# A decoder block on one core: order of the first loads, of the router's steps, and the semaphores of the expert weights

### What is the reference?

```python
h = rmsnorm(x, mix_norm)
z_lru, z_gate, z_sgu, z_merge = split(h @ w_in)          # 1024 x 6144
xa  = causal_depthwise_conv(z_lru, conv_w, conv_b)
y_a = rg_lru(xa, ...) * gelu(z_gate)                      # gated linear recurrence
y_b = spatial_gating(gelu(z_sgu), ...)                    # chunks of 128 tokens
merged = sigmoid(m_a) * y_a + sigmoid(m_b) * y_b
x = x + merged @ w_out
t = rmsnorm(x, ffn_norm)
g_prob = softmax(t @ w_rg + b_rg);  g_top, g_idx = top_k(g_prob, 1)
e_prob = softmax((t @ w_re + b_re)[group g_idx]);  e_top, e_idx = top_k(e_prob, 2)
gate = g_top * e_top / sum(e_top)
x = x + sum over the two experts e of a token: gate * ((silu(t @ w1[e]) * (t @ w3[e])) @ w2[e])
x = x + sigmoid(rmsnorm(x, ple_norm) @ ple_gate_w) * (p @ ple_up_w)
out = rmsnorm(x, final_norm)
```

### What does the change do?

The sqrt table is loaded ahead of x. Of the parameter vectors only `mix_norm` is loaded between the chunks of x and transposed first; the others, and the spatial weights, are requested after the first five weight units, and transposed after unit 0. The loads of `wa` and `wi` wait for the transposes of x. Units 0 to 3 go row block by row block and wait for each part of hT by itself. In the router, all four transposes go ahead of the router matmuls, whose chunks have a bank each; the counting takes five matmuls over several chunks at once; tables of positions keep their layout by expert and are read with a stride; the expert weights of the tokens (softmax) are computed after the second `select`; the first two gathers read the index table directly; the second index sum goes ahead of the first transposes of rows. The loads of w1 and w3 of a slot share one semaphore, and those of w2 one.

```diff
-        MM = table("MM", [NC, E], F32R)
+        MM = table("MM", [NC + 1, E], F32R)
...
-        posr = table("posr", [PAIRS, NC, 2])
-        dstr = table("dstr", [PAIRS, NC, 2])
+        posr = table("posr", [NC, E])
+        dstr = table("dstr", [NC, E])
...
-        pair_loaded = [[sem(f"pair_loaded{s}{i}") for i in range(6)] for s in range(3)]
+        w13_loaded, w2_loaded = ([sem(f"{n}_loaded{s}") for s in range(3)] for n in ("w13", "w2"))
...
-                    sp.dma_start(w13[s][e][:, m, :, :], src).then_inc(pair_loaded[s][i], 16)
+                    sp.dma_start(w13[s][e][:, m, :, :], src).then_inc(w13_loaded[s], 16)
...
-                    sp.dma_start(w2[s][:, e, :, :], src).then_inc(pair_loaded[s][i], 16)
-            for c in range(NC):
-                sp.dma_start(x[:, c, :], A["x"][0, c * P:(c + 1) * P, :]).then_inc(x_loaded[c], 16)
-            for name in PAR_INPUTS:
+                    sp.dma_start(w2[s][:, e, :, :], src).then_inc(w2_loaded[s], 16)
+            def load_par(name, loaded):
...
+            for c in range(NC):
+                sp.dma_start(x[:, c, :], A["x"][0, c * P:(c + 1) * P, :]).then_inc(x_loaded[c], 16)
+                if c == 1:
+                    load_par("mix_norm", mix_loaded)
...
                 if n == RING - 1:
+                    for name in PAR_INPUTS[1:]:
+                        load_par(name, par_loaded)
+                    sp.dma_start(ws_raw[:], A["sgu_ws"][0].rearrange("g t s -> t g s")).then_inc(ws_loaded, 16)
...
-            for s in started:
-                pool.sem_inc(s, START)
+            nc.gpsimd.memset(stat[:, 0:1], EPS).then_inc(eps_ready, 1)
             nc.gpsimd.memset(ident[:], 0.0).then_inc(zeroed, 1)
-            nc.gpsimd.memset(ones[:], 1.0).then_inc(ones_ready, 1)
-            nc.gpsimd.memset(stat[:, 0:1], EPS).then_inc(eps_ready, 1)
             pool.wait_ge(zeroed, 1)
...
+            for s in started:
+                pool.sem_inc(s, START)
+            nc.gpsimd.memset(ones[:], 1.0).then_inc(ones_ready, 1)
...
+            pool.wait_ge(x_T, NC)
...
+            nc.gpsimd.memset(MM[:, NC, :].bitcast(F32), 0.0).then_inc(tables_ready, 1)
+            nc.gpsimd.iota(iota_row[:], [[1, CAP]], base=1, channel_multiplier=0,
...
-            def gather():
+            def gather(tokens):
                 pool.indirect_dma_start(out=rows_sb[:].rearrange("p k n -> p (k n)"), out_offset=None, in_=n2_rows[:, :],
-                                        in_offset=bass.IndirectOffsetOnAxis(ap=src_st[:, 0:1], axis=0),
+                                        in_offset=bass.IndirectOffsetOnAxis(ap=tokens, axis=0),
                                         bounds_check=last_token, oob_is_err=False).then_inc(rows_loaded, 16)
...
-                nc.gpsimd.tensor_copy(src_st[:], tok_idx[:, g:g + 1]).then_inc(src_staged, 1)
-                pool.wait_ge(src_staged, g + 1)
                 if g == 0:
                     pool.wait_ge(rows_cleared, 1)
                 else:
                     pool.wait_ge(rows_T, g)
-                gather()
+                gather(tok_idx[:, g:g + 1])
...
-                pool.wait_ge(src_staged, g + 3)
+                pool.wait_ge(src_staged, g + 1)
                 pool.wait_ge(rows_T, g + 2)
                 pool.sem_inc(pool_passed, 1)
-                gather()
+                gather(src_st[:, 0:1])
...
+            act.wait_ge(eps_ready, 1)
+            nc.scalar.activation(stat[:, 1:2], stat[:, 0:1], ACT.Sqrt).then_inc(root_loaded, 1)
             for c in range(NC):
                 act.wait_ge(x_loaded[c], 16)
...
+            act.wait_ge(par_ready, 2)
             nc.scalar.activation(sp_t[:, 0, :], lam, ACT.Abs).then_inc(softplus_abs, 1)
...
-                if c == 2:
+                if c == 0:
                     dve.wait_ge(par_T, 1)
-                    nc.vector.tensor_copy(par[:, 0:N_RAW, :].rearrange("p a b -> p (a b)"),
-                                          bank[7][:, 0:N_RAW * NB]).then_inc(par_ready, 1)
+                    nc.vector.tensor_copy(par[:, pi["mix_norm"], :], bank[7][:, 0:NB]).then_inc(par_ready, 1)
...
-            for n in range(1, 4):
+            split_low(1, 2)
+            dve.wait_ge(par_T, 2)
+            nc.vector.tensor_copy(par[:, 1:N_RAW, :].rearrange("p a b -> p (a b)"),
+                                  bank[7][:, NB:N_RAW * NB]).then_inc(par_ready, 1)
+            for n in range(2, 4):
                 split_low(n, n + 1)
...
-            def second_norm(c):
+            def second_half(c):
+                dve.wait_ge(wout_done, c + 1)
+                xs = x[:, c, HALF:D]
+                tt(xs, xs, bank[4 + c][:], ALU.add).then_inc(x1_half, 1)
+            def router_input(c):
                 dve.wait_ge(x1_T, c + 1)
-                if c == 0:
-                    dve.wait_ge(router_loaded, 16 * 5)
-                    dve.wait_ge(tables_ready, 5)
-                    dve.wait_ge(ones_ready, 1)
-                    nc.vector.tensor_copy(upper_r[:], upper[:]).then_inc(counters_ready, 1)
-                    nc.vector.tensor_copy(ones_r[:], ones[:]).then_inc(counters_ready, 1)
...
+            def second_norm(c):
                 dve.wait_ge(std2_ready, c + 1)
...
+            def logits(c):
+                dve.wait_ge(router_done, c + 1)
+                stt(lg[:, c, :], bank[4 + c][:, 0:NR], stat[:, 32 + c:33 + c], b_r[:], ALU.mult,
+                    ALU.add).then_inc(logits_ready, 1)
...
                 for e in range(2):
                     rows = slice(e * CAP, (e + 1) * CAP)
                     ts(row_z[rows, 0:1], bank[4][rows, e:e + 1], 0.0, float(4 * T), ALU.is_equal, ALU.mult).then_inc(row_z_ready, 1)
+                for e in range(2):
+                    rows = slice(e * CAP, (e + 1) * CAP)
                     dve.wait_ge(row_z_ready, g * 2 + (e + 1))
                     stt(row_idx[rows, bass.ds(g, 1)], bank[4][rows, e:e + 1], -1.0, row_z[rows, 0:1],
                         ALU.add, ALU.add).then_inc(row_idx_ready, 1)
...
             def route():
                 red = nc.vector.tensor_reduce
-                dve.wait_ge(router_done, NC)
-                for c in range(NC):
-                    ins = stt(lg[:, c, :], bank[4][:, c * NR:(c + 1) * NR], stat[:, 32 + c:33 + c], b_r[:], ALU.mult, ALU.add)
-                    ins.then_inc(dve_chain, 1)
-                chain[0] += NC
-                dve.wait_ge(dve_chain, chain[0])
...
-                tt(t_g[:], gl, col[:, 0, :].unsqueeze(2).broadcast_to((P, NC, NG)), ALU.subtract).then_inc(group_shift, 1)
...
-                tt(col[:, 4, :], col[:, 3, :], col[:, 2, :], ALU.subtract).then_inc(second_shift, 1)
                 first_of(one2[:], t_e[:], col[:, 1, :], rank_row[:], es2[:], col[:, 3, :], EG)
-                for one, M in ((one1, M1), (one2, M2)):
-                    link(tt(M[:].rearrange("p c (g e) -> p c g e", g=NG), one_g[:].unsqueeze(3).broadcast_to((P, NC, NG, EG)),
-                            one[:].unsqueeze(2).broadcast_to((P, NC, NG, EG)), ALU.mult))
-                tt(MM[:], M1[:], M2[:], ALU.add).then_inc(masks_ready, 1)
-                dve.wait_ge(group_exp, 1)
...
+                link(tt(t_e[:], one1[:], one2[:], ALU.add))
+                by_expert = lambda w: w[:, 0:NC, :].rearrange("p c (g e) -> p c g e", g=NG)
+                of_group = one_g[:].unsqueeze(3).broadcast_to((P, NC, NG, EG))
+                tt(by_expert(MM), of_group, t_e[:].unsqueeze(2).broadcast_to((P, NC, NG, EG)), ALU.mult).then_inc(masks_ready, 1)
+                link(tt(by_expert(M2), of_group, one2[:].unsqueeze(2).broadcast_to((P, NC, NG, EG)), ALU.mult))
...
+                dve.wait_ge(masks_ready, 1)
+                masks = MM[:, 0:NC, :].bitcast(F32)
+                link(tt(prod[:], masks, tok_col[:].unsqueeze(2).broadcast_to((P, NC, E)), ALU.mult))
+                link(stt(dstr[:], M2[:], float(T), prod[:], ALU.mult, ALU.add))
+                stage_dst(0)
                 dve.wait_ge(pos_done, 1)
-                dve.wait_ge(masks_ready, 1)
-                link(stt(prod[:], bank[5][:, 0:NC * E].rearrange("p (c e) -> p c e", c=NC), 1.0, MM[:].bitcast(F32), ALU.add, ALU.mult))
-                by_pair = lambda w: w[:].rearrange("p c (i t) -> p c i t", t=2)
-                link(ts(posr[:].rearrange("p i c t -> p c i t"), by_pair(prod), -1.0, None, ALU.add))
-                link(tt(prod[:], MM[:].bitcast(F32), tok_col[:].unsqueeze(2).broadcast_to((P, NC, E)), ALU.mult))
-                link(stt(prod[:], M2[:], float(T), prod[:], ALU.mult, ALU.add))
-                link(nc.vector.tensor_copy(dstr[:].rearrange("p i c t -> p c i t"), by_pair(prod)))
-                select(0, 0)
+                link(stt(posr[:], bank[5][:, 0:NC * E].rearrange("p (c e) -> p c e", c=NC), 1.0, masks, ALU.add, ALU.mult))
+                stage_sel(0, iota_row)
...
-                link(nc.vector.tensor_copy(job_at_i[:], job_at[:]))
```

(176 more changed lines are left out.)

### What does the profiler show before the change?

How to read it: one execution, slowest core, us unless ns; L and a number is a source line. 1 busy time by engine, 2 the same in 40 slices (tenths; PEclk the granted TensorE clock), 3 DMA queues, 4 the chain that set the end, 5 groups by cost and what they waited for, 6 DMA issues and landing times.

```text
span 744.8 us, 9651 instructions
## 1 busy us (share of the span) xinstructions
PE 666.2 (89%) x3069; PEld 444.1 (60%) x3070; DVE 345.0 (46%) x625; ACT 282.5 (38%) x371; POOL 102.3 (14%) x146
## 2 busy tenths in 40 slices
PE   3799999999999999999827998999989897786995
PEld 3678787787787877888723333333333332235884
DVE  2551765656646656654372323323233232437554
ACT  4621466475584665732201211212112121226364
POOL 3000020220211202020010211212213111300000
PEclk9899999999999999999756999999999998999898
DMA  9323322222323324656852569889999999956002
GB/s 252 120 83 112 86 86 84 84 84 84 105 76 95 90 84 152 242 179 283 356 200 93 195 244 383 360 323 418 416 416 415 417 417 418 414 220 255 1 1 113
DMA packets 76161, 157.48 MB, mean 211 GB/s; under 512 B 6667, under 2 KB 49299, under 8 KB 67952
## 3 DMA queue, kind: packets, MB, share of 16 engines
q1 hardware_dynamic: 69584, 145.82, 52.3%
q0 software_dynamic: 5984, 9.35, 3.8%
q10 hardware_dynamic: 576, 2.10, 0.7%
HBM read 154.89 MB, written 14.16 MB: 227 GB/s over the span
## 4 chain that ended last, share of the span: by engine, by line
PE 68%; DMA 18%; issue 5%; DVE 3%; SPq 2%; ACT 2%; POOL 1%; POOLq 0%; DVEq 0%
PE bank L1124 16%; PE bank L1126 16%; PE bank L1125 16%; DMA rows_sb<-n_rows,src_st 11%; PE bank L1279 7%; PE bank L1296 4%; DMA w<-in_expert_w_dram 3%; PE bank L1261 3%; DMA raw<-in_w_in_dram 1%; DMA y_rows<-y_sb,dst_idx_st 1%; SPq L284 1%; ACT gate_hi L637 1%; DVE gT L979 1%; PE bank L1173 1%; PE bank L1179 1%
## 5 line engine op out<-in xcount | busy, mean ns | idle before, releaser
L1279 PE MATMUL bank<-w,gT 128*64 128x512 f32 x608 | 141.3, 619 | 10.5 <-DMA w<-in_expert_w_dram 7.7
L1124 PE MATMUL bank<-hT_hi,w_hi 128*128 128x512 f32 x320 | 128.7, 402 | 0.0
L1126 PE MATMUL bank<-hT_hi,w_lo 128*128 128x512 f32 x320 | 124.7, 390 | 0.0
L1125 PE MATMUL bank<-hT_lo,w_hi 128*128 128x512 f32 x320 | 124.5, 389 | 0.0
L1279 PEld LDWEIGHTS bank<-w,gT 128*64 128x64 f32 x608 | 46.6, 143 | 101.7 <-issue 101.7
L739 DVE TENSOR_TENSOR w_lo<-raw,w_hi 128x1024 fp32r<-128x1024 f32 x56 | 68.0, 1224 | 57.9 <-ACT w_hi L553 37.2
L1296 PE MATMUL bank<-w,hidT 128*64 128x512 f32 x304 | 71.1, 611 | 9.0 <-ACT hidT L624 9.0
L986 DVE TENSOR_TENSOR hid<-sil,bank 128x256 f32<-128x256 f32 x19 | 8.0, 422 | 138.5 <-ACT sil L622 138.5
L1125 PEld LDWEIGHTS bank<-hT_lo,w_hi 128*128 128x128 f32 x320 | 60.1, 188 | 14.0 <-issue 1.9
L1124 PEld LDWEIGHTS bank<-hT_hi,w_hi 128*128 128x128 f32 x320 | 60.1, 188 | 13.8 <-issue 1.9
L1126 PEld LDWEIGHTS bank<-hT_hi,w_lo 128*128 128x128 f32 x320 | 60.1, 188 | 12.8
(11 more groups left out here) (252 smaller groups left out, 1002.5 us busy)
## 6 DMA issues: line engine op xcount, KB each, us to landing
w<-in_expert_w_dram SPq DMA_DIRECT2D x96, 1024.0 KB, 16.3
raw<-in_w_in_dram SPq DMA_DIRECT2D x48, 512.0 KB, 3.7
raw<-in_w_out_dram SPq DMA_DIRECT2D x8, 512.0 KB, 4.3
gate_raw<-in_ple_gate_w_dram SPq DMA_DIRECT2D x4, 1024.0 KB, 24.0
yg<-y_rows SPq DMA_DIRECT2D x8, 512.0 KB, 7.6
x_res<-in_x_dram SPq DMA_DIRECT2D x4, 512.0 KB, 4.8
n_rows<-n ACTq DMA_DIRECT2D x4, 512.0 KB, 5.2
out_dram<-o_sb SPq DMA_DIRECT2D x4, 512.0 KB, 2.7
```

The costliest lines, as they stand in the source:

```text
L1124: mm(dst, hi_s, hi_m, start=start, stop=False)
L1125: mm(dst, hi_s, lo_m, start=False, stop=False)
L1126: return mm(dst, lo_s, hi_m, start=False, stop=stop)
L1279: last = mm(bank[0][rows[e], :], gT[:, k, rows[e]], w13[s][e][:, :, k, :], start=(k == 0), stop=(k == NK - 1))
```

### How long did it take before?

| what | value |
|---|---|
| time, median of three | 745.34 us |
| profiled execution, its own time | 746.54 us |
| its span | 744.8 us |
| TensorE matmuls busy | 666.2 us (89%) |
| VectorE, ScalarE, GpSimd busy | 345.0, 282.5, 102.3 us |
| mean granted TensorE clock | 0.951 |
| first product of the lead-in begins | 22.72 us |
| last w_out product begins | 355.67 us |
| last router matmul group ends, logits begin | 372.26 us |
| gather of job 0 issued | 386.98 us |
| first matmul of job 0 | 397.25 us |
| last expert weights landed | 651.8 us |
| DMA between 500 and 550, 550 and 600, 600 and 650 us | 416, 417, 416 GB/s |

### What did the forecast say?

Two stretches of TensorE waits set the pace where the change acts; the expert stage is bound by its weight stream. Lead-in 7 us plus router 6 to 11 make 13 to 18, middle 16: 729.5 us, between 723 and 736.

### Faster or slower?

New time over old: 0.9757, so faster.

The changed kernel takes 727.19 us (median of four runs, 726.77 to 728.64), the kernel before 746.16 us (742.26 to 747.83): 19.0 us less, a ratio of 0.9757 with a 95% interval of 0.9715 to 0.9798. The profiled execution took 728.64 us, the slowest of the four.

What follows compares the result with a forecast made beforehand.

Steps and rivals of the forecast that it cites:

- The expert stage only shifts: Expert stage: bound by its weight stream (DMA share 1.02), so an earlier first job should shift that stream whole.
- Router, 6 to 11 us: Router up to the first gather: logits 2 to 7 us sooner, first gather another 4.4 us forward, about 0.3 given back.
- the lower branch: Router logits: end at 370 us if the clock falls near 361, against 365.3 all at full rate; 372.2 before.
- counting, tables and the gather without its copy: Between logits and first gather: 5 matmuls for 14, position tables off the path, no index copy; 4.4 us forward.
- The index sum placed ahead of the row transposes: Behind the first gather: transposes placed behind the second index sum give back about 0.3 us.
- Lead-in, 7 us: Before the first products: one-vector wait, table load off the chain, earlier weight units, one part of hT; about 7 us less.
- Products that wait for one part of hT: Lead-in: products need one finished part of hT, not four; no size of its own within the 7 us.
- Transposes near 13.5, products near 15.5: Lead-in: transposes of x end near 13.5 us, not 17.66; products begin near 15.5, not 22.72.
- Strided tables, 1 us for each job: Expert jobs: strided position tables cost each of 19 jobs 1 us before its gather, 748 us; slower by over 1%: 0.02.

### Why was the prediction right?

The forecast was 729.5 us, 723 to 736; measured were 727.19 us, against 746.16 us before. The main cause is that the first job starts 16.0 us earlier (381.21 against 397.25 us) and that the expert stage passes nearly all of it on. Two parts make it up, and each was put back alone: without the new lead-in the kernel took 737.52 us, without the new router 737.03 us.

- **The expert stage only shifts: right.** The stream of expert weights took 232.3 us from its first reload to the start of the last job, 231.9 us before, and of the 16.0 us gained at the first job 15.5 are left at the last gate.
- **Router, 6 to 11 us: right, 8.1 us.** The logits were said to come 2 to 7 us sooner, depending on when the clock falls. From the last w_out product to complete logits it took 13.4 us where it had taken 17.4, 4.0 us less, of which 0.5 us are logits now worked out ahead of the last matmul group. So it was nearer the lower branch: the granted clock was 0.79 between 350 and 355 us and 0.50 from then on, and the router matmuls of four chunks took 10.9 us, where full rate (3.65 us for two chunks) would have made it 7.3. The next step, counting, tables and the gather without its copy, was put at 4.4 us and took 9.52 us where it had taken 13.94: 4.4. How these 4.4 us divide between the three was not tested. The index sum placed ahead of the row transposes was to give back 0.3 us; from gather to job 0 it is 10.60 us against 10.27.
- **Lead-in, 7 us: right in size at 7.9 us, for a reason partly wrong.** The prediction gave the credit to the wait for one vector, the sqrt table, weight units requested 3 us sooner, and products that wait for one part of hT and not for four. With the requests in their old order the kernel took 727.72 us, the same time. What kept weight unit 0 back (the first 512 KB of w_in, which ScalarE must split before the products) was the wa and wi loads (weights of the recurrence's gates) that GpSimd requests in front of it or beside it. While they were under way, full DMA engines moved 211 GB/s in place of 360; the prediction had not named them. That their small pieces are the reason is likely but not shown. Unit 0 requested ahead of them, or the wa and wi loads made to wait, is each enough to have unit 0 in time. With both undone the kernel took 736.30 us, on a chip where the kernel before took 745.59. The wait for one vector alone would not have given the gain: in that run the vector came only at 10.57 us, unit 0 was split only at 18.65 us, and the first product came at 21.78 us, against 22.72 before.
- **Products that wait for one part of hT: right, about 2 us.** The first product began 0.90 us after VectorE began the low parts of hT (15.42 to 16.32 us), where it had been 2.87 us (19.85 to 22.72 us). With both load measures undone it was 0.90 us too, which is why the first product was sooner there than before although unit 0 was later (18.65 against 17.62 us). This part was not put back alone.
- **Transposes near 13.5, products near 15.5: late by 1.2 and 0.8 us.** The chain of norms lost 1.44 us to chunk 2 of x, which arrived at 8.4 us and now shares the DMA engines with weight units requested from 2.99 us on. With the old router but the same lead-in, that wait was 0.31 us and the first product came at 14.62 us, so the wait varies from one execution to another. The sqrt table's 1.28 us did leave the chain.
- **Left out: the clock of the first products.** They ran at half rate from 22.72 to 27.1 us before and at full rate from the first one now. At the end of unit 0 the gain is 8.5 us (its slot is requested again at 22.09 us, not 30.60), 2.1 us more than at the first product; 7.9 are left at the last w_out product. TensorE's gap before the products had been 5.06 us and is 1.66; gaps of 4.71 and 5.45 us in two other kernels were followed by half rate too. The Trainium skill, "TensorE: Matmul & The Clock Gate", section "What's actually happening", says that the clock is gated by how busy TensorE has been of late; here the trace agrees. In the router it does not, if busy is read from the profile: see the last section.
- **Strided tables, 1 us for each job, as the way to a slower kernel: did not happen.** The 0/1 table of a job, `sel`, takes VectorE 0.69 us with the strided table as without.
- **Semaphores: rightly given no price.** Shared semaphores alone, in the kernel before, gave 747.93 against 746.16 us, ratio 1.0004 (0.9972 to 1.0037).
- **The forecast was 3 us short in the difference,** 16 of 19.0 us. In the profiled pair, 2.4 us of that are the last gate's first products, which ran at full rate after and at half rate before. No part of the change touches them, so as far as the forecast goes these 2.4 us are luck.

### What carries over to other kernels?

When the DMA engines are full at the start, look at GB/s beside their busy share. Where full engines move half of what they move elsewhere (here 211 for 360 GB/s), look for the load that is under way only there; if nobody needs it yet, it can wait for an event of the chain or be requested behind what is needed first. Before a stage that is bound by a stream, a microsecond saved ahead of the stream's first request was worth a microsecond at the end here: 16.0 us at the first job, 15.5 us at the last gate. When several changes aim at one wait, put them back one by one and together: here each alone looked free.

### What did the runs show of the hardware?

- **The clock can fall under a TensorE that has no idle time in the profile.** Between 350 and 360 us the changed kernel's TensorE ran the router's matmuls of 36 columns back to back. Busy time by stretch: length, then TensorE, its weight loads, VectorE, ScalarE, GpSimd, and last clock, DMA share, GB/s:

```profile
345.00:350.00 5.00, 5.00 (x33) 4.28 (x31) 1.95 (x4) 1.45 (x3) 0.00 (x0) 1.00 0.38 123
350.00:355.00 5.00, 5.00 (x38) 5.00 (x38) 3.12 (x8) 1.44 (x3) 0.00 (x0) 0.79 1.02 414
355.00:360.00 5.00, 5.00 (x25) 5.00 (x25) 1.54 (x3) 1.28 (x1) 0.00 (x0) 0.50 1.01 403
```

  With 5.00 us busy in each of the last two, it went from its full level (2.4 GHz) to half (1.2 GHz). In the kernel before, the fall came in a stretch with a gap of 1.4 us, and it could be put down to that:

```profile
360.00:365.00 5.00, 3.62 (x20) 3.38 (x19) 3.14 (x5) 1.27 (x3) 0.00 (x0) 0.68 1.04 433
```

  Which property of these matmuls does it was not tested.

- **The same wait does not always cost the clock.** Ahead of the last gate's first product TensorE waits 3.8 us in each of the eight kernels profiled. The first products then ran at half rate in the kernel before:

```profile
687.59 0.76 PE L1124 MATMUL bank<-gate_hi,h3T_hi 128*128 128x512 f32 x1 [3.78 <-issue]
688.15 0.63 PE L1125 MATMUL bank<-gate_lo,h3T_hi 128*128 128x512 f32 x1
```

  and at full rate in the changed one:

```profile
672.12 0.47 PE L1161 MATMUL bank<-gate_hi,h3T_hi 128*128 128x512 f32 x1 [3.77 <-issue]
672.42 0.40 PE L1162 MATMUL bank<-gate_lo,h3T_hi 128*128 128x512 f32 x1
```

  With the request order put back, and with wa and wi early, they began at full rate and fell within 1.5 us; in the other four they began at half rate. Over the first 24 products the difference is 2.4 us, 8.01 against 5.57 us. Nothing in the change touches this place, and what decides is open.
